# A swap in VectorE's hand-written step list: the add of a finished group of mixings against the query or key operation

## The chip, the cores and the metric

The kernel runs on one core of a Trainium2 chip. The metric is the device time of one execution in microseconds (us). The profile names the engines PE (TensorE), DVE (VectorE), ACT (ScalarE), POOL (GpSimd) and SP (SyncE). PSUM is the memory into which TensorE writes, in eight banks; VectorE and ScalarE read it out.

## The reference

The reference is one step of a small diffusion backbone: two layers over 1024 sample tokens and 128 prompt tokens of width 1024. Each layer normalises its input and runs three branches on it (a Fourier mixing, a pooling and an attention), gates them, projects them back and adds them to the input. The change touches the attention alone. With 8 heads, per head and block of 128 queries:

```
q = (rmsnorm(q_lat) @ w_q_up)         # rotary part turned by position; scaled
k, v = rmsnorm(kv_lat) @ w_kv_up      # 1024 new sample keys + 128 cached; prompt: its own 128
s = q @ k.T / sqrt(96)
p = softmax(s)
o = p @ v                             # then o * silu(c_z), and the branch's projection
```

All is float32.

## The kernel before, in words

Matrix products are made with split operands: a value is held as a high part (rounded to a faster format) and a low part (the rest), and a product is three passes (lines 1607 to 1609). So whatever TensorE writes and later reads again is read out of PSUM twice: ScalarE copies the high part, VectorE subtracts to get the low part.

The attention of a layer goes over 8 heads times 9 blocks of 128 queries (the ninth block is the prompt's), 72 blocks, in a loop of 75 iterations that each engine runs in an order written out by hand (PE_STEP and DVE_STEP, lines 195 to 198; ScalarE's and GpSimd's in their own loops). Iteration number s counts on through the heads; below it is given as head h and iteration j (0 to 8) of that head. An iteration, which takes some 4.5 us, does this:

- TensorE: three times a turn (L1798, the transposition of a third of the block before's probabilities, 384 keys), a score (three passes, a third of the next block) and a few mixings (L1823 and L1824, probabilities by values). Behind the third turn it also transposes the inverse row sums (L1802). Then, in iterations 1 to 6 of heads 0 to 6, it makes one item for the next head: a third of its queries (iterations 1 to 3) or a chunk of its keys (4 to 6).
- VectorE: the last maximum of the block and its negated maximum (L1450, L1456); then DVE_STEP: the query or key operation that belongs to TensorE's item of the iteration before ("beside", L1416 for a query and L1420 for a key), the add ("unmix", L1484), the low part of the first turn ("low", L1463), the row sum and its inverse ("sum", L1469 and L1474), maxima of the next block ("max") and the other two low parts.
- ScalarE: the lift (L867) first, then for each third the high part of a turn (L848; behind the third also the copy of the transposed inverse sums, L855) and an exponential (L832); the high part of a query (L875) after the first third; the high part of a key chunk (L879) at the iteration's end; in iterations 1 and 2 of heads 2, 4 and 6 the split of the values of two heads (L890) after that.
- GpSimd: the low part of queries (L1075) and of values (L1067), and for a finished group the product with the gate (L1088, L1091).

A group of mixings is two blocks of a head (or the prompt's block alone): five groups a head. A group gathers in PSUM bank 5, the only one it has, with the sums of the high values in one half of the partitions and of the low values in the other. When it is finished, ScalarE lifts the one half to the partitions of the other (L867, into mixed_out), and VectorE adds the half that is still in PSUM and thereby frees bank 5 for the next group (L1484). The result stands on partitions 0 to 63 for an even head and on 64 to 127 for an odd one. A group of head h finishes in TensorE's iterations 4, 6 and 8 of head h, and 1 and 2 of head h + 1, and VectorE handles it one iteration later, in its iterations 5, 7, and 0, 2, 3 of the next head. The query or key operations are in VectorE's iterations 2 to 7 (query thirds in 2 to 4, key chunks in 5 to 7). So an iteration has both in j = 2 and 3 of heads 1 to 6 (the add being that of the head before) and in j = 5 and 7 of heads 0 to 6.

The turns and the query and key items share PSUM banks 6 and 7 by turns, in TensorE's order. In an iteration with such an item there are four: turn, turn, turn, item. So the second turn of the iteration that follows goes to the bank of the item, and waits until VectorE's query or key operation has read it out; the first and third turn go to the other bank.

The add waits for two things, that the bank is full and that the lift is done:

```
1481:  b = filled(dve, l, "mixed", G)
1482:  dve.wait_ge(S("lifted"), g + 1)
1484:  v.tensor_tensor(mixed_out[rows, 0:w], PS[rows, b, 0:w], mixed_out[rows, 0:w], ALU.add)\
1485:      .then_inc(bank_free[b], 1)
```

The query operation (L1416) waits for its bank alone (and for qtmp, its output buffer, to be free), the key operation (L1420) also for ScalarE's high part (L879). VectorE's loop goes through the list:

```
1493:  for what, c in DVE_STEP:
1496:      if what == "unmix" and s and mixed_in(s - 1):
1497:          unmix(*mixed_in(s - 1))
1498:      if what == "beside" and s:
1499:          for it in beside(s - 1):
1500:              beside_dve(*it)
```

Of the kernel before, what the change touches and what calls it, by code (L numbers as in the profile page):

```python
# [185 lines left out]
def score_item(m, c):  # L186
# [7 lines left out]
STEPS = TILES + 3  # L194
PE_STEP = (("turn", 0), ("score", 0), ("mix", 0), ("turn", 1), ("score", 1), ("mix", 1),
           ("turn", 2), ("score", 2), ("mix", 2))
DVE_STEP = (("beside", 0), ("unmix", 0), ("low", 0), ("sum", 0), ("max", 0), ("low", 1),
            ("max", 1), ("low", 2))
GATE_STEPS = (TILES - TT + 2, TILES - TT + 4)
BESIDE_STEPS = (1, 2, 3, 4, 5, 6)  # L200
# [64 lines left out]
def hybrid_step(nc, x_prompt, x_sample, cache_ckv, cache_krope, c, c_ctx, norm_g, w_mod, b_mod, w_in,  # L265
# [903 lines left out]
    def _(dve):  # L1169
# [87 lines left out]
        for l in range(DEPTH):  # L1257
# [194 lines left out]
            def negmaxes(m):  # L1452
                dve.wait_ge(S("partmax"), l * HEADS * (3 * TT - 2) + score_item(m, parts(m) - 1) + 1)
                if m >= 2:
                    read_out(dve, l, "score", score_item(m - 2, parts(m - 2) - 1))
                v.tensor_reduce(negmax[:, m % 2:m % 2 + 1], partmax[:, m % 2, 0:parts(m)], AX.X, ALU.max, negate=True)\  # L1456
                    .then_inc(S("negmax"), 1)
# [31 lines left out]
            for s in range(STEPS):  # L1489
                if s < TILES:  # L1490
                    maxes(s, parts(s) - 1)
                    negmaxes(s)
                for what, c in DVE_STEP:
                    if what == "sum" and 1 <= s <= TILES:
# [459 lines left out]
```

## Time and profile before

| | |
|---|---|
| three timed runs | 2221.91, 2223.52, 2224.67 us; median 2223.52 |
| the profiled execution | 2222.64 us, of which the span of the trace is 2220.4 us |
| granted TensorE clock | 0.993 of full speed over the span |
| attention, layer 0 | about 300 to 636 us of the span |
| attention, layer 1 | about 1395 to 1720 us of the span |

A row of a timeline has the start (us from the span's start), the duration, the engine, the line and the operation, what it writes and reads, its shape and how many were merged; in brackets, if there was one, the idle time of the engine just before it and what ended that. Two operations of one engine may overlap in it, as the next starts while the one before still writes. A row of the waits says which line of an engine waited for which line of another: total, times, longest.

### The profile page before, as it was taken

Reading aid. Unit: us, or ns where it says so; the run is one execution under the profiler, and the core shown is the slowest. Engines: PE = TensorE matmul, PEld = TensorE weight load, DVE = VectorE, ACT = ScalarE, POOL = GpSimd, SP = SyncE. Lnnn points to the kernel's source line nnn. Section 1 sums busy time; section 2 is a strip of 40 time slices with the busy share of each in tenths; the row PEclk is TensorE's granted clock in tenths of the full one; section 3 lists DMA queues with packets and bytes.
Section 4 is the critical chain, followed back from the end, with each engine's and each line's share of the span. In section 5 each row is a group of like instructions: output and inputs, shape, how many; then the busy total and the mean of one; then the engine's idle time right before and its main releaser. Section 6 shows DMA issues by size and latency. Waiting matters only on the chain.

```text
span 2220.4 us, 35875 instructions
## 1 busy us (share of the span) xinstructions
PE 2131.5 (96%) x13185; PEld 2035.3 (92%) x13185; DVE 1090.4 (49%) x2823; ACT 886.7 (40%) x2223; POOL 653.6 (29%) x560
## 2 busy tenths in 40 slices
PE   7999999999999999999999999999999999999997
PEld 5899878888899999999989997888888999999997
DVE  2441268888864667663162314888886111120213
ACT  2521267777831212113152214777777112111312
POOL 1323122322322234333441311222323223343342
PEclk8999999999999999999999999999999999999999
DMA  9811000000343333224255100000005111111232
GB/s 275 267 33 31 26 1 1 1 1 1 121 155 85 95 83 100 78 63 143 74 197 163 40 1 26 1 2 1 1 14 192 48 36 48 40 46 39 65 124 85
DMA packets 194622, 155.67 MB, mean 70 GB/s; under 512 B 8637, under 2 KB 186001, under 8 KB 193425
## 3 DMA queue, kind: packets, MB, share of 16 engines
q1 hardware_dynamic: 194448, 153.38, 22.2%
q8 instruction: 106, 1.74, 0.3%
q14 instruction: 68, 0.55, 0.1%
HBM read 124.89 MB, written 28.48 MB: 69 GB/s over the span
## 4 chain that ended last, share of the span: by engine, by line
PE 84%; DVE 7%; ACT 4%; issue 3%; DMA 1%; POOL 0%; SPq 0%; DVEq 0%; POOLq 0%; ACTq 0%
PE ps L1607 23%; PE ps L1609 23%; PE ps L1608 23%; PE ps L1798 5%; PE ps L1823 3%; PE ps L1824 2%; DVE partmax L1450 1%; DVE probsT L1463 1%; PE ps L1617 1%; DVE kT L1420 1%; ACT kT L879 1%; PE ps L1841 1%; ACT probsT L848 1%; DVE xn_high L1201 1%; ACT probs L832 1%
## 5 line engine op out<-in xcount | busy, mean ns | idle before, releaser
L1607 PE MATMUL ps<-xn_high,split_br 128*128 128x384 f32 x1584 | 531.8, 336 | 0.0
L1609 PE MATMUL ps<-xn_high,split_br 128*128 128x384 f32 x1584 | 529.5, 334 | 0.0
L1608 PE MATMUL ps<-xn_low,split_br 128*128 128x384 f32 x1584 | 529.3, 334 | 0.0
L960 ACT ACTIVATE sigmoids<-ps 128x384 f32<-128x384 f32 x144 | 70.4, 492 | 613.5 <-PE ps L1609 613.5
L1608 PEld LDWEIGHTS ps<-xn_low,split_br 128*128 128x128 f32 x1584 | 297.5, 188 | 0.0
L1607 PEld LDWEIGHTS ps<-xn_high,split_br 128*128 128x128 f32 x1584 | 297.4, 188 | 0.0
L1609 PEld LDWEIGHTS ps<-xn_high,split_br 128*128 128x128 f32 x1584 | 297.3, 188 | 0.0
L1002 POOL TENSOR_TENSOR split_br<-raw,split_br 128x1024 fp32r<-128x1024 f32 x82 | 198.2, 2418 | 320.4 <-ACT split_br L693 320.4
L1463 DVE TENSOR_TENSOR probsT<-ps,probsT 128x384 fp32r<-128x384 f32 x384 | 213.1, 555 | 70.1 <-ACT sum_inv_rows L855 42.7
L832 ACT ACTIVATE probs<-ps,negmax 128x384 f32<-128x384 f32 (+1 forms) x400 | 229.1, 573 | 29.3 <-DVE negmax L1456 28.7
L1798 PE MATMUL ps<-ident,probs 128*128 128x128 f32 x1168 | 197.5, 276 | 31.0 <-DVE kT L1420 15.8
L848 ACT ACTIVATE probsT<-ps 128x384 fp32r<-128x384 f32 x384 | 188.6, 491 | 79.9 <-PE ps L1798 46.7
L1450 DVE TENSOR_REDUCE partmax<-ps 128x1 f32<-128x384 f32 (+1 forms) x400 | 212.1, 534 | 2.0 <-PE ps L1609 1.8
L1541 DVE TENSOR_TENSOR products<-ps,sigmoids 128x384 f32<-128x384 f32 x96 | 53.5, 557 | 293.0 <-PE ps L1609 240.3
L1798 PEld LDWEIGHTS ps<-ident,probs 128*128 128x128 f32 x1168 | 132.0, 140 | 70.6 <-issue 65.3
L1136 POOL TENSOR_TENSOR merged<-merged,products 128x384 f32<-128x384 f32 x90 | 92.2, 1025 | 334.7 <-DVE products L1541 333.8
L1607 PE MATMUL ps<-split_br,xn_high 128*128 128x256 f32 (+1 forms) x576 | 182.2, 316 | 5.3 <-DVE xn_low L1204 5.0
L1609 PE MATMUL ps<-split_br,xn_low 128*128 128x256 f32 (+1 forms) x576 | 178.7, 310 | 0.0
L1608 PE MATMUL ps<-split_br,xn_high 128*128 128x256 f32 (+1 forms) x576 | 178.7, 310 | 0.0
L1823 PE MATMUL ps<-probsT,head_values 128*128 128x256 f32 x576 | 156.3, 291 | 12.0 <-DVE mixed_out L1484 12.0
L1607 PE MATMUL ps<-kT,qT 128*128 128x384 f32 (+1 forms) x400 | 163.3, 408 | 1.6 <-ACT probs L832 1.0
L1091 POOL TENSOR_TENSOR branch<-mixed_out,branch 64x256 f32<-64x256 f32 (+1 forms) x80 | 54.2, 678 | 335.3 <-DVE mixed_out L1484 334.4
(227 smaller groups left out, 4197.4 us busy)
## 6 DMA issues: line engine op xcount, KB each, us to landing
raw<-in_w_in SPq DMA_DIRECT2D x74, 512.0 KB, 3.9
raw<-in_w_mod SPq DMA_DIRECT2D x48, 512.0 KB, 5.0
park_high<-xn_high SPq DMA_DIRECT2D x6, 1536.0 KB, 6.4
park_low<-xn_low SPq DMA_DIRECT2D x6, 1536.0 KB, 10.6
xn_high<-park_high SPq DMA_DIRECT2D x2, 4608.0 KB, 16.0
rows<-in_x_sample SPq DMA_DIRECT2D x16, 512.0 KB, 6.8
raw<-in_w_out SPq DMA_DIRECT2D x16, 512.0 KB, 6.5
rows_mid<-rows SPq DMA_DIRECT2D x9, 512.0 KB, 2.6
```

What stands on the lines that cost most here:

```text
L832: a.activation((P0, P1)[m % 2][:, c * CH:c * CH + w], PS[:, b, 0:w], ACT.Exp, bias=negmax[:, m % 2:m % 2 + 1], accum_out=partsum[:, m % 2, ...
L848: ins = a.activation(turned_place(m, gg, 0), PS[:, b, 0:n * P].rearrange("p (k c) -> p k c", k=n), ACT.Copy)
L960: a.activation(sig[:, ch, :], PS[:, b, 0:CH], ACT.Sigmoid).then_inc(bank_free[b], 1)
L1002: g.tensor_tensor(d[:, 1], raw_unit(n), d[:, 0].bitcast(F32), ALU.subtract).then_inc(S("split_low"), 1)
L1136: g.tensor_tensor(Y[:, u % KF, sl], Y[:, u % KF, sl], prod[:, q % 2, :], ALU.add).then_inc(S("y_sum"), 1)
L1450: v.tensor_reduce(partmax[:, m % 2, c:c + 1], PS[:, b, 0:w], AX.X, ALU.max).then_inc(S("partmax"), 1)
L1463: v.tensor_tensor(turned_place(m, gg, 1), PS[:, b, 0:n * P].rearrange("p (k c) -> p k c", k=n), turned_place(m, gg, 0).bitcast(F32), ALU.s ...
L1607: mm(out, wh, xh, start=first, stop=False)
L1608: mm(out, wh, xl, start=False, stop=False)
L1609: return mm(out, wl, xh, start=False, stop=last)
L1798: ins = nc.tensor.transpose(PS[:, b, q * P:(q + 1) * P], (P0, P1)[m % 2][:, (3 * gg + q) * P:(3 * gg + q + 1) * P], ident[:])
L1823: mm(PS[:, b, 0:w], vhl, xh, start=(kt == 0 or gr == 4), stop=False)
```

## The change

Two entries of VectorE's step list trade places: the add stands ahead of the query or key operation. The list is read in both layers. An iteration that has only one of the two does the same as before.

```diff
-DVE_STEP = (("beside", 0), ("unmix", 0), ("low", 0), ("sum", 0), ("max", 0), ("low", 1),
+DVE_STEP = (("unmix", 0), ("beside", 0), ("low", 0), ("sum", 0), ("max", 0), ("low", 1),
             ("max", 1), ("low", 2))
```

## Rows read from the trace of the kernel before

**Rows 1.** The page: busy time of each engine; the chain that ended last, by engine.

```profile
PE 2131.5 (96%) x13185; PEld 2035.3 (92%) x13185; DVE 1090.4 (49%) x2823; ACT 886.7 (40%) x2223; POOL 653.6 (29%) x560
...
PE 84%; DVE 7%; ACT 4%; issue 3%; DMA 1%; POOL 0%; SPq 0%; DVEq 0%; POOLq 0%; ACTq 0%
```

**Rows 2.** Windows: the attention stretches; length, then busy us by engine, clock, DMA.

```profile
300.00:636.00 336.00, 313.42 (x2124) 285.96 (x2123) 271.41 (x767) 258.63 (x770) 95.62 (x114) 1.00 0.10 36
1395.00:1720.00 325.00, 302.31 (x2059) 276.17 (x2058) 261.19 (x739) 251.17 (x750) 91.30 (x110) 1.00 0.10 36
```

**Rows 3.** Waits of TensorE, whole span.

```profile
PE ps L1798 <- DVE kT L1420: 15.8, 42, 0.5
...
PE ps L1823 <- DVE mixed_out L1484: 12.0, 20, 0.7
```

**Rows 4.** Timeline of layer 0, head 5, iteration 2: VectorE, TensorE, ScalarE.

```profile
514.74 0.56 DVE L1416 TENSOR_TENSOR q_value<-ps,q_scale 128x384 f32<-128x384 f32 x1
515.21 0.41 DVE L1484 TENSOR_TENSOR mixed_out<-ps,mixed_out 64x256 f32<-64x256 f32 x1
515.58 0.56 DVE L1463 TENSOR_TENSOR probsT<-ps,probsT 128x384 fp32r<-128x384 f32 x1
...
515.44 0.52 PE L1798 MATMUL ps<-ident,probs 128*128 128x128 f32 x3
...
516.85 0.27 PE L1802 MATMUL ps<-ident,sum_inv 128*128 128x128 f32 x1
...
517.26 0.51 ACT L848 ACTIVATE probsT<-ps 128x384 fp32r<-128x384 f32 x1
```

**Rows 5.** Timeline of layer 0, head 6, iterations 2 and 3: the same engines.

```profile
555.68 0.38 ACT L867 ACTIVATE mixed_out<-ps 64x256 f32<-64x256 f32 x1
...
555.98 0.52 PE L1798 MATMUL ps<-ident,probs 128*128 128x128 f32 x3
...
556.16 0.43 DVE L1484 TENSOR_TENSOR mixed_out<-ps,mixed_out 64x256 f32<-64x256 f32 x1 [0.32 <-ACT mixed_out L867]
...
557.74 0.27 PE L1802 MATMUL ps<-ident,sum_inv 128*128 128x128 f32 x1
...
558.36 0.51 ACT L848 ACTIVATE probsT<-ps 128x384 fp32r<-128x384 f32 x1
...
560.27 0.56 DVE L1416 TENSOR_TENSOR q_value<-ps,q_scale 128x384 f32<-128x384 f32 x1
...
560.86 0.29 DVE L1484 TENSOR_TENSOR mixed_out<-ps,mixed_out 64x128 f32<-64x128 f32 x1
```

**Rows 6.** Timeline of layer 0, head 5, iteration 5: ScalarE and VectorE.

```profile
529.08 0.38 ACT L867 ACTIVATE mixed_out<-ps 64x256 f32<-64x256 f32 x1
...
529.16 0.68 DVE L1420 TENSOR_TENSOR kT<-ps,kT 64x512 fp32r<-64x512 f32 x1 [0.18 <-ACT kT L879]
529.87 0.43 DVE L1484 TENSOR_TENSOR mixed_out<-ps,mixed_out 64x256 f32<-64x256 f32 x1
530.33 0.56 DVE L1463 TENSOR_TENSOR probsT<-ps,probsT 128x384 fp32r<-128x384 f32 x1
```

**Rows 7.** Timeline of layer 0, head 6, iterations 5 and 7: ScalarE and VectorE.

```profile
570.19 0.38 ACT L867 ACTIVATE mixed_out<-ps 64x256 f32<-64x256 f32 x1
...
570.26 0.68 DVE L1420 TENSOR_TENSOR kT<-ps,kT 64x512 fp32r<-64x512 f32 x1 [0.17 <-ACT kT L879]
570.87 0.41 DVE L1484 TENSOR_TENSOR mixed_out<-ps,mixed_out 64x256 f32<-64x256 f32 x1
...
580.05 0.38 ACT L867 ACTIVATE mixed_out<-ps 64x256 f32<-64x256 f32 x1
...
580.43 0.42 DVE L1420 TENSOR_TENSOR kT<-ps,kT 64x256 fp32r<-64x256 f32 x1
580.77 0.41 DVE L1484 TENSOR_TENSOR mixed_out<-ps,mixed_out 64x256 f32<-64x256 f32 x1
```

**Rows 8.** Timeline of TensorE at the start of head 6, layer 0.

```profile
548.30 0.39 PE L1823 MATMUL ps<-probsT,head_values 128*128 128x256 f32 x1 [0.71 <-DVE mixed_out L1484]
```

## The prediction

> **What bounds the kernel now.** I read the page first: TensorE is busy 96% of the span and carries 84% of the chain that ended last, VectorE 7%, ScalarE 4% [rows 1]. So what changes the time is what changes the idle time of TensorE, and only in the stretches where VectorE runs the edited list. Those are the two attention stretches, one per layer. By windows they last 336 and 325 us, with TensorE busy 313.4 and 302.3 us at a granted clock of 1.00 [rows 2]: 45 us of TensorE idle in all, while VectorE is busy 81% and ScalarE 77%. Nobody there has much room.
>
> Third, who TensorE waits for [rows 3]: 15.8 us on the key operation (42 waits), 12.0 us on the add itself (20 waits). The reader is to see that both operations of the swapped pair hold TensorE up. What decides is in which steps.
>
> Last, the timeline of a few steps. The attention bank that the query or key operation frees (two banks, four items a step) is the one that the second turn of the step writes. In iteration 2 of head 5 the query operation ends at 514.74 + 0.56 = 515.30 and the second turn starts at 515.44, 0.14 later [rows 4]. The key operation is the wait of the first row of [rows 3], once in each of the 21 pairs of head and key chunk per layer. So the operation that is to come second now is the one that TensorE stands behind.
>
> **The change, part by part.** It removes and adds no instruction, no DMA and no wait in number, and moves nothing on another queue (SP's and GpSimd's lists stay as they are). In each iteration that has both, VectorE issues the add, then the query or key operation. Both occur in iterations 2 and 3 (query thirds 0 and 1) of heads 1 to 6, and in 5 and 7 (key chunks 0 and 2) of heads 0 to 6: 12 + 14 = 26 swaps a layer, 52 in all.
>
> What becomes earlier is the bank of the mixings and, on GpSimd, the product with the gate. The next group's mixings come behind the second turn in TensorE's list, and the product is on nobody's path (GpSimd is busy 29%), so I cost both at nothing. If that cover were gone, it would be rival 1.
>
> What becomes later is the query or key operation, by the add's slot and also by the add's own wait: the add needs the lift, a ScalarE copy of the other half. Behind the waiting add stand the query or key operation, the subtraction of the first turn, the sum and the maxima; behind the query or key operation wait TensorE's second turn and, for a query, ScalarE's copy of it. The prices, each as the delay of the second turn:
>
> Odd heads, iteration 2: the add is not held (the lift is done long before). It takes 515.21 to 515.58, 0.37 us [rows 4]. The second turn is 0.37 late. What reaches the next iteration is less: the row-sum transpose at 516.85 + 0.27 then ends at 517.49, ScalarE's last copy of the step can start some 0.08 later at 517.57 instead of 517.26, where it had been behind its own work [rows 4]. So 0.31 arrives. Iteration 3 adds a 128-wide add, about 0.24 (0.29 for one such [rows 5], less the 0.04 by which the next start overlaps [rows 4]). Together 0.55.
>
> Even heads, iteration 2: here ScalarE first splits the values of two heads and lifts only at 555.68 to 556.06; the add starts at 556.16, 0.10 behind, and cannot be earlier in the new order either [rows 5]. It ends at 556.59, the query operation then runs from 556.62 to 557.18, and the second turn starts at 557.32 instead of 555.98: 1.34 late. Turn to row-sum transpose took 1.41 in the step without a stall (515.44 to 516.85 [rows 4]), so the transpose starts at 558.73, ends at 559.00, and ScalarE's copy starts at 559.08 instead of 558.36 [rows 5]: 0.72 arrives and 0.62 is given back. In iteration 3 the add costs its 0.29 and a full stop of about 0.15 on its two sides (next paragraph), 0.44. Together 1.16.
>
> The full stop: in odd heads the add lies on partitions 64 to 127 and starts at 529.87, 0.03 behind the end of the key operation (529.16 + 0.68), and the subtraction behind it starts 0.03 after its end (530.30) [rows 6]. In even heads, on 0 to 63, the add at 570.87 starts 0.07 before the key operation has ended (570.94) [rows 7]. For queries it is the other way round, since the add in iterations 2 and 3 is that of the head before. An operation behind an add in the upper half I price like that subtraction.
>
> Here a rule would make more of it. The Trainium skill (VectorE: DVE Perf Modes, section "The DRAIN you can't avoid") says that the next operation does not start until the pipe has emptied. By that every swap would pay a full stop, some 0.1 us in about 34 swaps more, and the time would be 2253.8; the start of 570.87 inside the key operation says no [rows 7].
>
> Iteration 5: the lift stands behind ScalarE's copy of the same key chunk, 529.08 to 529.46 [rows 6], so the add starts at 529.56, ends at 529.99, and the key operation starts at 530.02 instead of 529.16: 0.86 in odd heads. In even heads (and head 0) the lift ends at 570.57, the add starts at 570.67, the key operation 0.35 later at 571.02 instead of 570.26: 0.76 [rows 7].
>
> Iteration 7: the lift ends at 580.43, the add starts at 580.53, the key operation 0.35 later at 580.88 instead of 580.43 [rows 7]: 0.45. Odd heads pay up to 0.1 more; I take 0.45 for all.
>
> None of this is given back later, I expect: the turns, scores and mixings behind the second turn follow each other without a gap, the last subtraction and the next maximum hang on ScalarE's copy behind TensorE's transpose, and the wait at a head's start [rows 8] hangs on that maximum. The stretch is one chain that moves as a whole.
>
> The sum per layer: head 0, 0.76 + 0.45 = 1.21; three even heads 1.16 + 1.21 = 2.37 each; three odd heads 0.55 + 0.86 + 0.45 = 1.86 each; head 7 nothing. 1.21 + 3 x (2.37 + 1.86) = 13.9, for two layers 27.8 us. The profiled execution took 2222.64 us, 0.9 below the median of the three (2223.52); 2222.64 + 27.8 = **2250.4 us**.
>
> The bounds: if nothing were given back between the iterations, even heads pay 1.34 + 0.44 + 1.21 = 2.99, odd ones 0.37 + 0.24 + 0.86 + 0.55 = 2.02, a layer 1.21 + 3 x 5.01 = 16.2, in all 32.5: 2255.1. If the add never waited for the lift and only its slot counted, 12 x 0.37 + 12 x 0.24 + 28 x 0.35 = 17.1: 2239.7. I stay near the middle because rows for both effects are there.
>
> **The rivals.** 1. Faster: the one bank of the mixings comes free sooner, and the 12.0 us of waits on the add go: 2222.64 - 12.0 = 2210.6. For it: 20 waits of up to 0.7 us. Against it: in each layer seven of them stand in the first iteration of heads 1 to 7, as at 548.30 [rows 8], where no query or key operation is in the list, and three in head 7, which has none at all. It decides only if such a wait stands in a swapped step. The Trainium skill (PSUM — Partial Sum Buffer, summary of rules) advises "Evacuate promptly", which speaks for this rival; by the trace it is the other bank that is late.
>
> 2. No change: the delay is given back within the step, as 0.62 of 1.34 is in even heads, because ScalarE was behind anyway. It would need 0.35 us of such room in each of the 52 steps; in iterations 5 and 7 TensorE already waits for the key operation and ScalarE waits for TensorE, so I see none. Time about 2223.
>
> 3. Slower by the slot alone: the lift comes earlier than today's rows because ScalarE too shifts against VectorE. 2239.7. Against it: in iteration 5 lift and key copy are neighbours in ScalarE's list, whatever the shift.
>
> 4. Slower, nothing given back: 2255.1.
>
> **How the numbers follow.** Forecast 0.68, rival 1 0.03, rival 2 0.04, rival 3 0.12, rival 4 0.13. A change of under 0.2% (4.4 us) can't be told from none here. Faster 0.03; same 0.05 (rival 2 and a little of 3); slower 0.92. The range 2238 to 2257 takes in rivals 3 and 4 and leaves out the first two.
>
> **What would show it.** In the trace after: the add in swapped steps starts 0.10 behind its lift, the query or key operation at or after the add's end; TensorE's waits on the key operation grow from 15.8 us by about 28 x 0.6, and waits on the query operation appear, over 1 us in iteration 2 of heads 2, 4 and 6; the waits on the add stay near 12 us and 20. The two attention stretches grow by some 14 us each, all else keeps its length. The prediction is wrong if those stretches grow by under 8 us each, if ScalarE's copies in iteration 5 no longer wait for TensorE, or if the waits on the add vanish.

## The result, and the profile after

The changed kernel takes 2248.05 us (median of 4 runs, 2246.49 to 2253.17), the kernel before 2222.72 us in the runs beside it (4 runs, 2220.64 to 2224.67): a ratio of 1.012 with a 95% interval of 1.0107 to 1.0133, or 25.3 us slower. The profiled execution of the changed kernel took 2246.49 us, its span 2244.5 us, at a granted clock of 0.994 (before 0.993).

The page of the kernel after, busy time of each engine and the chain by engine, against [rows 1]:

```profile
PE 2124.8 (95%) x13185; PEld 2034.8 (91%) x13185; DVE 1090.9 (49%) x2823; ACT 891.4 (40%) x2223; POOL 653.4 (29%) x560
...
PE 81%; DVE 8%; ACT 5%; issue 4%; DMA 1%; POOL 0%; SPq 0%; DVEq 0%; POOLq 0%; ACTq 0%
```

The counts are the same, and no engine's busy time differs by more than 7 us. VectorE and ScalarE have a little more of the chain, TensorE less. So the time went into waits.

Where it went shows in windows cut at events: from the first to the last row-sum transpose (L1802) of each attention. The kernel before:

```profile
309.41:624.65 315.24, 293.46 (x2005) 266.97 (x2004) 261.28 (x744) 247.90 (x748) 87.64 (x106) 1.00 0.09 32
1391.08:1706.79 315.71, 293.62 (x2006) 267.14 (x2005) 261.13 (x744) 247.89 (x748) 87.67 (x106) 1.00 0.09 32
```

The kernel after:

```profile
307.30:635.18 327.88, 291.05 (x2005) 266.93 (x2004) 261.63 (x744) 250.09 (x748) 87.39 (x106) 1.00 0.08 31
1402.47:1730.84 328.37, 291.02 (x2005) 266.89 (x2004) 261.53 (x744) 250.19 (x748) 87.41 (x106) 1.00 0.08 31
```

The stretches grew by 327.88 - 315.24 = 12.64 and 328.37 - 315.71 = 12.66 us: 25.3 in all, as much as the medians differ. The rest of the span moved by -2.1 us ahead of the first stretch, +0.9 between the two and +0.1 behind the second; over the twelve profiled kernels of this document the first of these ranges over 2.65 us (307.30 to 309.95) and the second over 3.8 (766.4 to 770.2), whatever was changed.

Who TensorE waited for in the kernel after, against [rows 3]:

```profile
PE ps L1798 <- DVE kT L1420: 33.7, 42, 1.3
...
PE ps L1798 <- DVE q_value L1416: 14.6, 24, 1.3
...
PE ps L1823 <- DVE mixed_out L1484: 12.1, 20, 0.7
```

The waits on the key operation more than doubled (15.8 before), waits on the query operation appeared, and those on the add, which now comes sooner in the list, stayed as they were (12.0, 20). TensorE thus stands 17.9 + 14.6 = 32.5 us longer for the two operations, of which 25.3 reach the end.

Which iteration pays what is read from the distance between successive row-sum transposes. Head 6, layer 0, iterations 1 to 3, the kernel before (the middle one is in [rows 5], at 557.74):

```profile
553.07 0.27 PE L1802 MATMUL ps<-ident,sum_inv 128*128 128x128 f32 x1
...
562.66 0.27 PE L1802 MATMUL ps<-ident,sum_inv 128*128 128x128 f32 x1
```

and the kernel after:

```profile
561.35 0.27 PE L1802 MATMUL ps<-ident,sum_inv 128*128 128x128 f32 x1
...
567.01 0.27 PE L1802 MATMUL ps<-ident,sum_inv 128*128 128x128 f32 x1
...
572.04 0.27 PE L1802 MATMUL ps<-ident,sum_inv 128*128 128x128 f32 x1
```

Iteration 2 went from 4.67 to 5.66 us, iteration 3 from 4.92 to 5.03. Read in this way over a whole layer (both layers agree, but for iteration 2 of head 3, 0.45 in layer 1), us per iteration, the growth of an iteration that shows only in the next one's transpose counted with it:

| | iterations 2 + 3 | iteration 5 | iteration 7 | per head |
|---|---|---|---|---|
| head 0 | - | 0.75 | 0.38 | 1.13 |
| heads 1, 3, 5 | 0.33 + 0.07 | 0.86 | 0.36 | 1.62 |
| heads 2, 4, 6 | 0.99 + 0.11 | 0.75 | 0.38 | 2.22 |
| head 7 | - | - | - | 0.0 |

1.13 + 3 x (1.62 + 2.22) = 12.65, the stretch's growth.

The mechanism, at its plainest in an odd head, iteration 2 (head 5), timeline of the kernel after, against [rows 4]:

```profile
521.36 0.42 DVE L1484 TENSOR_TENSOR mixed_out<-ps,mixed_out 64x256 f32<-64x256 f32 x1
...
521.70 0.54 DVE L1416 TENSOR_TENSOR q_value<-ps,q_scale 128x384 f32<-128x384 f32 x1
...
522.39 0.52 PE L1798 MATMUL ps<-ident,probs 128*128 128x128 f32 x3 [0.31 <-DVE q_value L1416]
...
523.80 0.27 PE L1802 MATMUL ps<-ident,sum_inv 128*128 128x128 f32 x1
...
524.11 0.49 ACT L848 ACTIVATE probsT<-ps 128x384 fp32r<-128x384 f32 x1
```

The add takes the first slot (521.36 to 521.70), the query operation the second, and the second turn starts 0.15 behind the query operation's end, having stood 0.31 for it. In the even head 6, iteration 2, against [rows 5], the add itself stands for the lift, and everything behind it stands too:

```profile
563.96 0.38 ACT L867 ACTIVATE mixed_out<-ps 64x256 f32<-64x256 f32 x1
...
564.44 0.43 DVE L1484 TENSOR_TENSOR mixed_out<-ps,mixed_out 64x256 f32<-64x256 f32 x1 [0.81 <-ACT mixed_out L867]
...
564.89 0.56 DVE L1416 TENSOR_TENSOR q_value<-ps,q_scale 128x384 f32<-128x384 f32 x1
...
565.60 0.52 PE L1798 MATMUL ps<-ident,probs 128*128 128x128 f32 x3 [1.30 <-DVE q_value L1416]
...
567.32 0.49 ACT L848 ACTIVATE probsT<-ps 128x384 fp32r<-128x384 f32 x1
```

And iteration 5, here head 5, against [rows 6]: the key operation no longer starts beside the lift but 0.56 behind its end.

```profile
536.11 0.38 ACT L867 ACTIVATE mixed_out<-ps 64x256 f32<-64x256 f32 x1
...
536.59 0.43 DVE L1484 TENSOR_TENSOR mixed_out<-ps,mixed_out 64x256 f32<-64x256 f32 x1 [0.58 <-ACT mixed_out L867]
537.05 0.68 DVE L1420 TENSOR_TENSOR kT<-ps,kT 64x512 fp32r<-64x512 f32 x1
...
537.88 0.52 PE L1798 MATMUL ps<-ident,probs 128*128 128x128 f32 x3 [1.33 <-DVE kT L1420]
```

### The profile page after: what moved, and what is told of

It reads as the page before. It is cut to its first block, busy times and chain, and to the rows that moved or that the text cites. A ratio compares the mean times of both kernels' runs of the same rounds, so it can differ in the third digit from the quotient of the medians.

```text
span 2244.5 us, 35875 instructions
## 1 busy us (share of the span) xinstructions
PE 2124.8 (95%) x13185; PEld 2034.8 (91%) x13185; DVE 1090.9 (49%) x2823; ACT 891.4 (40%) x2223; POOL 653.4 (29%) x560
## 4 chain that ended last, share of the span: by engine, by line
PE 81%; DVE 8%; ACT 5%; issue 4%; DMA 1%; POOL 0%; SPq 0%; DVEq 0%; POOLq 0%; ACTq 0%
PE ps L1607 22%; PE ps L1609 22%; PE ps L1608 22%; PE ps L1798 5%; PE ps L1823 2%; PE ps L1824 2%; DVE partmax L1450 2%; ACT probsT L848 2%; DVE kT L1420 1%; DVE probsT L1463 1%; DMA raw<-in_w_mod 1%; PE ps L1617 1%; PE ps L1841 1%; DVE q_value L1416 1%; PE ps L1802 1%
## 5 line engine op out<-in xcount | busy, mean ns | idle before, releaser
L1823 PE MATMUL ps<-probsT,head_values 128*128 128x256 f32 x576 | 156.1, 291 | 12.1 <-DVE mixed_out L1484 12.1
```

Source lines behind the costliest of these rows:

```text
L1823: mm(PS[:, b, 0:w], vhl, xh, start=(kt == 0 or gr == 4), stop=False)
```

## The experiments

All times are medians beside runs of the kernel before on the same chip. "Per iteration" is again the distance of row-sum transposes, and "a layer" the growth of its stretch from first to last row-sum transpose against the kernel before.

**1 and 2. Each half alone.** The swap in iterations 2 and 3 only (with the query operations), and in 5 and 7 only (with the key operations).

```diff
+ADD_FIRST = (("unmix", 0), ("beside", 0)) + DVE_STEP[2:]
-                for what, c in DVE_STEP:
+                for what, c in (ADD_FIRST if s % TT in (2, 3) else DVE_STEP):   # second kernel: (5, 7)
```

> The swap in iterations 2 and 3 alone (query thirds; 24 swaps), keys as before. Theory (the second turn waits for the query or key operation, which now stands behind the add and the add's lift): the trace after shows the row-sum transposes of these iterations 0.99 and 0.11 us later in heads 2, 4, 6 and 0.33 and 0.07 in heads 1, 3, 5, so 3 x 1.10 + 3 x 0.40 = 4.5 a layer, +9.0 us. Rival 'slot alone' (the lift is no price): 12 x 0.37 + 12 x 0.24 = +7.3, with heads 2, 4, 6 paying no more than 1, 3, 5.

> The swap in iterations 5 and 7 alone (key chunks 0 and 2; 28 swaps), queries as before. Theory: 4 x 0.75 + 3 x 0.86 + 7 x 0.38 = 8.2 a layer by the trace after, +16.5 us; with the run of the queries alone it adds up to the whole, 25. Rival 'slot alone': 28 x 0.35 = +9.8. If the two parts don't add up, the parts hide each other.

Queries only: 2231.30 against 2222.22 us, +9.1 (ratio 1.0044, 1.0032 to 1.0057); a layer 4.66 and 4.61; odd heads +0.31 and +0.08, even ones +0.98 and +0.11. Keys only: 2238.83, +16.6 (1.0075, 1.0061 to 1.0089); a layer 8.22 and 8.09. The two add up to 25.7 against the whole change's 25.3. Both came as the theory had them. The keys' +16.6 (interval 13.6 to 19.8) is well above the 9.8 that the slot alone would have cost. The queries' +9.1 (7.1 to 12.7) can't be told from 7.3 by the time; the heads tell it, since by the slot alone even heads would pay no more than odd ones, and they paid 1.09 against 0.39. In the keys' kernel TensorE's waits on the key operation are 33.8 us, 42 times, as with the whole change; in the queries' kernel they are 15.8, as before.

**3. The other end of the same wait.** If what counts is that the second turn stands behind the query or key operation, TensorE can do something else first. VectorE's list is that of before; TensorE runs its second score ahead of its second turn.

```diff
+SCORE_FIRST = PE_STEP[:3] + (PE_STEP[4], PE_STEP[3]) + PE_STEP[5:]
-                for what, c in PE_STEP:
+                for what, c in (SCORE_FIRST if s % TT in (2, 3, 4, 5, 6) and s < TILES - TT else PE_STEP):
```

> VectorE's list as before; TensorE does the second score ahead of the second turn in iterations 2 to 6 of heads 0 to 6. Theory: the second turn is where TensorE waits, and a score is 0.52 us of other work for it: of the waits on the key operation the 28 in iterations 5 and 6 (0.47 each) go, -9 to -13 us. Rival 'VectorE's list is the bound of the step, TensorE only shows it': within 3 us of before, the wait comes back at another place of the step.

2206.69 against 2222.22 us: 15.5 us faster (0.993, 0.9918 to 0.9943), a little more than expected, and the best version of the study. Iterations 5 and 6 give most of it, some 0.5 us each (0.28 in iteration 5 of odd heads), and iterations 2 and 3 together some 0.26 a head: there too the second turn starts right behind the query operation, 0.14 in [rows 4]. A layer -8.0 and -8.3. The row of TensorE's waits on the key operation in this kernel, 15.8 us and 0.5 at most in [rows 3]:

```profile
PE ps L1798 <- DVE kT L1420: 2.7, 14, 0.2
```

So the wait of the second turn sets the end, and it can be covered.

**4. That and the swap.** The edits of 3 and of the whole change together.

```diff
+SCORE_FIRST = PE_STEP[:3] + (PE_STEP[4], PE_STEP[3]) + PE_STEP[5:]      # used as in 3
+ADD_FIRST = (("unmix", 0), ("beside", 0)) + DVE_STEP[2:]                # iterations 2, 3, 5, 7
```

> The changed list of VectorE, and TensorE does the second score ahead of the second turn in iterations 2 to 6 of heads 0 to 6. Theory: the score covers some 0.35 of each swap's delay in iterations 2 and 3 and the key operation's wait in 6; in iteration 5 the turn is as late as with the change alone but what follows it is shorter: in all +2 to +9 us against before, some 20 less than the change alone. Rival 'VectorE's list': +22 to +28, as the change alone, since VectorE's order is the same.

2224.71 us (11 runs) against 2222.22: +2.5 (1.001, 1.0002 to 1.0019). On top of 3 the swap costs 18.0 us instead of 25.3: a part of the delay falls where TensorE has a score to do, and what is longer than the score stays. Iteration 2 of even heads keeps +0.46 against the kernel before, and iteration 5 +0.21 to +0.35; iteration 7, where the score keeps its old place, keeps +0.34 to +0.38; waits on the key operation 19.3 us, 28 times. The rival that VectorE's own list carries the whole delay (+22 to +28 here) falls.

**5 and 6. The lift earlier.** With the swap, the lift at the end of ScalarE's iterations 1, 4 and 6, ahead of the values' split or the key copy, instead of at the start of the next; and as a control, the same move with VectorE's list of before.

```diff
+def lift_early(s):
+    return s % TT in (1, 4, 6) and mixed_in(s) and beside(s)
-                if s and mixed_in(s - 1):
+                if s and mixed_in(s - 1) and not lift_early(s - 1):
                     lift(*mixed_in(s - 1))
...
+                if lift_early(s):
+                    lift(*mixed_in(s))
                 for it in beside(s):
```

> The changed list of VectorE, and ScalarE does the lift at the end of its iterations 1, 4 and 6, ahead of the value split and the key copy, where it was the first thing of the next one. Theory (part of the price is the wait of the add for the lift): heads 2, 4, 6 no longer pay 0.99 in iteration 2 but some 0.3; iteration 5 pays 0.2 to 0.3 instead of 0.75 to 0.86, iteration 7 0.36 as before: 6 to 7 a layer, +13 us against before, 12 less than the change alone. Rival 'slot alone': the lift is no price, so it stays at +25.

> VectorE's list as before, with the early lift of ScalarE. It is the control for the run with both. Theory: ScalarE's key copy comes some 0.17 later in iteration 5 and 0.1 in 7 (the lift stands ahead of it), and the key operation with it: 7 x 0.27 = 1.9 a layer, +2 to +5 us; nothing in iterations 2 and 3 but a few tenths less in heads 2, 4, 6. Rival 'slot alone': 0.

With the swap 2240.77 against 2221.17 us, +19.6 (1.0085, 1.0071 to 1.0099) where +13 was expected: a miss. Iteration 5 did fall, from 0.75 and 0.86 to 0.20 and 0.31, and iteration 2 of even heads from 0.99 to 0.22. But iteration 3 of even heads rose from 0.11 to 1.10. Timeline of the kernel of experiment 5, head 6, iteration 3:

```profile
566.01 0.73 POOL L1091 TENSOR_TENSOR branch<-mixed_out,branch 64x256 f32<-64x256 f32 x1
...
566.84 0.27 ACT L867 ACTIVATE mixed_out<-ps 64x128 f32<-64x128 f32 x1 [1.08 <-POOL branch L1091]
...
567.21 0.29 DVE L1484 TENSOR_TENSOR mixed_out<-ps,mixed_out 64x128 f32<-64x128 f32 x1 [0.90 <-ACT mixed_out L867]
...
568.24 0.52 PE L1798 MATMUL ps<-ident,probs 128*128 128x128 f32 x3 [1.40 <-DVE q_value L1416]
```

The next lift writes the buffer that GpSimd's product of the last group still reads; the product is late behind the values' low part (L1067, 562.32 to 564.97), and lift, add, query operation and turn stand in a row behind it. The loss moved by one iteration. The control took 2228.76, +7.6 (1.0032, 1.002 to 1.0045), where +2 to +5 was expected, a miss as well: an earlier lift is no gift by itself. The key copy stands behind it now, and TensorE's waits on the key operation are 21.5 us instead of 15.8; iterations 5 and 7 pay some 0.2 us each. Iteration 3 of even heads pays 0.15 to 0.19, where a few tenths less had been expected.

**7 and 8. Does an earlier free bank of mixings pay at all?** In iterations with an add and no query or key operation, the add goes ahead of the last maximum: the waits on the add stand there. 7 has before's TensorE list, 8 that of experiment 3.

```diff
+                alone = s and mixed_in(s - 1) and not beside(s - 1)
+                if alone:
+                    unmix(*mixed_in(s - 1))
                 if s < TILES:
                     maxes(s, parts(s) - 1)
...
-                    if what == "unmix" and s and mixed_in(s - 1):
+                    if what == "unmix" and s and mixed_in(s - 1) and not alone:
```

> The list as before in iterations with a query or key operation; in those without one (iteration 0 of each head, and head 7) the add goes ahead of the last maximum too. Theory: there, and only there, TensorE waits for the add (20 waits, 12.0 us); the add comes 0.5 earlier, the maxima 0.37 later, for which ScalarE has room: the waits on the add fall to under 4 us, -3 to -10 us. Rival (the maxima are the bound): the add is earlier but ScalarE's exponentials are 0.37 later in 17 places a layer or so, 0 to +5 us.

> Both orders that give TensorE something: the second score ahead of the second turn (-15.5 us when alone), and the add ahead of the maxima in iterations without a query or key operation. They lie in different iterations, so by the theory they add up: -18 to -25 us against before. If they hide each other, no more than -16.

7: 2228.45 against 2221.17 us, +7.3 (1.0029, 1.0018 to 1.0041), where the theory had -3 to -10: a miss. The waits did go. TensorE's waits on the add in the kernel of experiment 7:

```profile
PE ps L1823 <- DVE mixed_out L1484: 2.9, 6, 1.0
```

from 12.0 and 20 in [rows 3]. But the gain of 0.43 us at the start of odd heads and some 0.3 at that of even ones was paid back, some 0.44, in the next iteration, since the maximum came later by the add; and head 7 lost 2.3 and 2.7 us in the two layers, in its iterations 2 to 8, where the add stands for its lift with the maximum behind it. Timeline of the kernel of experiment 7, head 7:

```profile
600.08 0.27 ACT L867 ACTIVATE mixed_out<-ps 64x128 f32<-64x128 f32 x1
...
600.45 0.28 DVE L1484 TENSOR_TENSOR mixed_out<-ps,mixed_out 64x128 f32<-64x128 f32 x1 [1.25 <-ACT mixed_out L867]
600.66 0.54 DVE L1450 TENSOR_REDUCE partmax<-ps 128x1 f32<-128x384 f32 x1
```

8: 2212.69 against 2221.17, -8.5 (0.9964, 0.995 to 0.9977), where -18 to -25 was expected, as 7 had been expected to gain. The parts add up: -15.5 + 7.3 = -8.2.

**9. The add later still.** Behind the query or key operation and the first low part.

```diff
+ADD_LATER = (("beside", 0), ("low", 0), ("unmix", 0)) + DVE_STEP[3:]    # iterations 2, 3, 5, 7 of heads 0 to 6
```

> The other direction: in the iterations that have both, the add goes behind the first turn's subtraction, one place later than before. Theory: the query and key operations keep their times (waits on them as before, 15.8 us for keys), but the next group's mixings stand right behind the second turn and now find their bank late, by 0.2 to 0.4 us in iterations 2 and 5 and 0.7 to 0.9 in 7: +10 to +24 us, as new waits on the add. Rival 'any operation ahead of the query or key operation is what costs, nothing behind it does': within 3 us of before.

2244.20 against 2220.98 us, +23.2 (1.0099, 1.0082 to 1.0116), a layer 10.06 and 10.83. TensorE's waits in the kernel of experiment 9:

```profile
PE ps L1823 <- DVE mixed_out L1484: 25.2, 40, 0.7
...
PE ps L1798 <- DVE kT L1420: 15.9, 42, 0.5
```

Now the bank of the mixings is the late one, and the query or key bank is as before. The waits on the add rose by 13.2 us, in iteration 7 and in iteration 2 of even heads; the stretches grew by 20.9, and where the rest goes was not taken apart. Of the three places that of before is the best: a move by one slot in either direction costs over 20 us.

**10. The lift earlier for the keys only**, with the swap: experiment 5 without its iteration 1.

```diff
+    return s % TT in (4, 6) and mixed_in(s) and beside(s)
```

> The changed list of VectorE, with ScalarE's early lift in its iterations 4 and 6 alone (keys), not in 1. In the run with all three, iteration 2 of heads 2, 4, 6 fell from 0.99 to 0.22 but iteration 3 rose from 0.11 to 1.10, since the next lift there waits for GpSimd's product, which stands behind the split of the values. Theory: without the early lift in 1 these heads pay 0.99 and 0.11 again, so the sum is the same: 4 x 0.20 + 3 x 0.31 + 7 x 0.31 + 3 x 1.10 + 3 x 0.40 = 8.4 a layer, +17 us. Rival 'the early lift in iteration 1 does cost what it loses in 3': under +13.

2239.73 against 2220.98 us, +18.75 (1.008, 1.0065 to 1.0095), a layer 8.52 and 8.45, about as expected. Iterations 2 and 3 of even heads are back at 0.99 and 0.11, iteration 5 at 0.20 and 0.31, iteration 7 at 0.28 and 0.33. So the earlier lift takes 0.55 us each off iteration 5, 14 x 0.55 = 7.7 of the 25.3 us. The same move costs 0.19 there without the swap (experiment 6); beside that control the swap costs iteration 5 some 0.01 in even heads and 0.12 in odd ones, because the add now has its slot while the key operation still waits for ScalarE's key copy. Timeline of the kernel of experiment 10, head 6, iteration 5:

```profile
578.18 0.59 ACT L879 ACTIVATE kT<-ps 64x512 fp32r<-64x512 f32 x1
...
578.43 0.42 DVE L1484 TENSOR_TENSOR mixed_out<-ps,mixed_out 64x256 f32<-64x256 f32 x1
...
578.87 0.68 DVE L1420 TENSOR_TENSOR kT<-ps,kT 64x512 fp32r<-64x512 f32 x1
```

## Why the prediction was right

2250.4 us was predicted and 2248.05 measured; the growth was predicted as 27.8 us and is 25.3. The mechanism was right and its terms were a little too large, most of all iterations 2 and 3 of odd heads and iteration 7. By its steps:

- **Who is late.** The operation that comes second holds up the second turn: right. The waits on the key operation rose by 17.9 us (28 x 0.6 = 16.8 was said), those on the query operation came with 1.30 us in iteration 2 of even heads, and experiment 3 shows the same wait from the other end.
- **The add's own wait.** It starts 0.10 behind the lift in the kernel after too (564.44 against 563.96 + 0.38; 536.59 against 536.49). Rival 3, the slot alone, falls: experiment 10 takes 7.7 us away in iteration 5 by moving nothing but the lift, and even heads pay more than odd ones in iteration 2.
- **Iteration 5**: 0.76 and 0.86 predicted, 0.75 and 0.86 measured.
- **Iterations 2 and 3 of even heads**: 1.16 predicted, 1.10 measured, and step by step the same. The row-sum transpose is 0.99 late, ScalarE's last copy follows 0.31 behind the transpose's start (567.01 to 567.32) where it had been 0.62 [rows 5], so 0.68 arrives in iteration 3 (0.72 predicted); from that copy to the next row-sum transpose is 4.72 us (567.32 to 572.04) against 4.30 (558.36 to 562.66), 0.42 more (0.44 predicted). That part of the delay is given back is enough against rival 4: of 32.5 us more that TensorE stands, 25.3 remain.
- **Iterations 2 and 3 of odd heads**: 0.55 predicted, 0.40 measured: two mis-sized terms. The first add's slot was 0.34 (521.36 to 521.70) where 0.37 had been taken, and ScalarE's last copy starts 0.31 behind the transpose's start (523.80, 524.11), before 0.41 [rows 4]; so 0.33 - 0.10 = 0.23 arrives where 0.31 had been worked out. The second add's slot was 0.21 (526.00 to 526.21) where 0.24 had been taken. That makes 0.44; the other 0.04 is two operations that took 0.02 less each, ScalarE's last copy (0.49, 0.51 in [rows 4]) and the query operation of iteration 3 (0.54, 0.56 before).
- **Iteration 7**: 0.45 predicted, 0.36 to 0.38 measured, also a matter of size. Turn to row-sum transpose is 1.15 us in the kernel after (591.57 to 592.72 in head 6) and 1.21 before (580.99 to 582.20), since the third turn had waited a little for the low part: 0.06 of the delay fell into that. In odd heads the second turn was 0.56 late (it stands 0.75 in place of 0.19), 0.11 more than was taken, but there turn to transpose shrank from 1.40 (539.89 to 541.29 in head 5) to 1.16 (548.35 to 549.51). So in these heads two errors of the prediction cancel in part, which is luck, and "None of this is given back later" didn't hold.
- **Nothing gained at the bank of mixings.** Rival 1 falls: the waits on the add stayed at 12.1 us, 20 times, and stand where the prediction said: in each layer seven in iteration 0 of heads 1 to 7 and three in head 7, as at the start of head 7 in the kernel after (against [rows 8]):

```profile
556.55 0.39 PE L1823 MATMUL ps<-probsT,head_values 128*128 128x256 f32 x1 [0.71 <-DVE mixed_out L1484]
```

Experiment 7 goes further: even a version that removes those waits isn't faster. The prediction said what the rival would need, and not this.

- **One chain**: head 7 grew by nothing and each swapped iteration by its own term, in both layers alike; right but for the give-backs above.

In experiment 4 iterations 2 and 3 of odd heads came out 0.15 and 0.10 us shorter than in the kernel before, though the swap is in them. That is the earlier score: experiment 3 has the same 0.16 and 0.10 without the swap, so behind an earlier score the swap costs these iterations nothing.

What stays open: the place of before is the best of three that were tried for all the iterations alike, and an order of its own for each iteration was not tried. Read by iteration, though, both other places lose in 5, in 7 and in 2 and 3 together (in experiment 9 at least 0.24, 0.72 and 0.20 us).

## What to carry to other kernels

What the runs of this one kernel suggest for others: of two operations on one engine that each free a buffer, the one whose buffer is reached next goes first, and an operation that waits for another engine doesn't stand ahead of one that is ready: its wait is passed on to everything behind it. A wait in the profile is worth its length only if what comes next on the chain isn't late anyway; taking it away by putting another operation later can only move the loss (iterations 2 and 3 of even heads in experiment 5, iterations 0 and 1 in experiment 7). Where a wait of some tenths of a microsecond recurs at the same place, independent work of the waiting engine put ahead of it covers it (experiment 3: 15.5 us).

## What the runs showed of the hardware

Two VectorE operations in a row overlap or not according to the partitions. In head 5, iteration 3 (lower half throughout), timeline of the kernel after, the query operation starts at 526.21, 0.07 before the add has ended:

```profile
526.00 0.28 DVE L1484 TENSOR_TENSOR mixed_out<-ps,mixed_out 64x128 f32<-64x128 f32 x1
...
526.21 0.54 DVE L1416 TENSOR_TENSOR q_value<-ps,q_scale 128x384 f32<-128x384 f32 x1
```

In head 6, iteration 3, the add lies on partitions 64 to 127, and the query operation starts at 569.65, 0.03 behind its end at 569.62:

```profile
569.33 0.29 DVE L1484 TENSOR_TENSOR mixed_out<-ps,mixed_out 64x128 f32<-64x128 f32 x1
...
569.65 0.56 DVE L1416 TENSOR_TENSOR q_value<-ps,q_scale 128x384 f32<-128x384 f32 x1
...
570.35 0.52 PE L1798 MATMUL ps<-ident,probs 128*128 128x128 f32 x3 [0.53 <-DVE q_value L1416]
```

The difference is 0.10 us for each change of the half. Over all 52 swapped pairs of the kernel after, the operation behind an add in the upper half starts 0.02 to 0.04 behind its end in 24 of 24, and behind one in the lower half 0.07 to 0.08 before its end in 27 of 28. The one exception, in iteration 2 of head 3 in layer 1, starts 0.04 behind (1531.79, the add's end at 1531.75); its cause stays open, and it is the iteration that grew by 0.45. The Trainium skill (VectorE: DVE Perf Modes, section "Two Vector instructions with no wait between them") gives this as a model: an operation whose operands start in another group of 32 partitions than those of the one before is held until all earlier ones have finished. These rows agree with it but for that exception, and the 526.21 goes against reading as one that holds everywhere the rule that the prediction weighed. The Trainium skill (VectorE: DVE Perf Modes, section "The DRAIN you can't avoid") doesn't say so much: that paragraph ends with the words that a next operation which is not held starts earlier.
